# A gated attention layer: the opening's load order and the last four tiles' normalisation are rearranged

**Profile.** One profiled execution on the slowest core, in us unless ns is written; L12 is line 12 of the kernel. 1 busy time (PEld: TensorE's weight loads), 2 busy tenths in 40 slices (PEclk: granted clock), 3 DMA queues, 4 the chain that ended last, 5 costly groups with the idle time before them and its releaser, 6 DMA issues.

```text
span 514.9 us, 10005 instructions; the slowest of 8 cores (509.0 to 514.9 us)
## 1 busy us (share of the span) xinstructions
PE 486.0 (94%) x3361; PEld 242.7 (47%) x3417; DVE 316.5 (61%) x468; ACT 326.3 (63%) x555; POOL 173.3 (34%) x221
## 2 busy tenths in 40 slices
PE   4789998899999999999999999999999999999994
PEld 1657553344554445444454445444454445444441
DVE  0757874573486457562694637763586547856776
ACT  1444346785769576867668665866569665737843
POOL 0320231471325212560226410372115833344114
PEclk8789999799999999999999999999999999999998
DMA  7999699039313921476224830557024421130125
GB/s 200 323 329 332 191 198 299 32 32 250 129 44 121 215 108 48 145 151 155 83 91 157 201 127 1 204 108 262 1 83 158 89 83 63 50 135 2 43 82 205
DMA packets 44115, 71.16 MB, mean 138 GB/s; under 512 B 27552, under 2 KB 27680, under 8 KB 44064
## 3 DMA queue, kind: packets, MB, share of 16 engines
q1 hardware_dynamic: 42768, 68.37, 44.0%
q0 software_dynamic: 1152, 2.10, 2.8%
q10 hardware_dynamic: 144, 0.05, 0.1%
HBM read 49.53 MB, written 16.78 MB: 129 GB/s over the span
## 4 chain that ended last, share of the span: by engine, by line
PE 88%; ACT 3%; issue 3%; DMA 2%; DVE 2%; POOL 0%; DVEq 0%; SPq 0%; POOLq 0%; ACTq 0%
PE pp L580 43%; PE pp L849 20%; PE pp L653 8%; PE pp L788 3%; PE pp L622 3%; DMA xa<-x 2%; PE pp L740 2%; PE pp L783 2%; PE pp L564 2%; PE pp L637 1%; PE pp L698 1%; PE pp L745 1%; PE pp L547 1%; PE pp L923 1%; ACT PT L751 1%
## 5 line engine op out<-in xcount | busy, mean ns | idle before, releaser
L580 PE MATMUL pp<-xT,w_fm 128*128 128x512 bf16 x1025 | 234.2, 381 | 3.3 <-issue 1.1
L580 PEld LDWEIGHTS pp<-xT,w_fm 128*128 128x128 bf16 x1056 | 102.2, 98 | 124.7 <-issue 4.9
L849 PE MATMUL pp<-w_out_bf,mixT 128*128 128x512 bf16 x490 | 116.7, 384 | 2.5 <-issue 1.8
L841 POOL TENSOR_TENSOR xe<-xe,bout_sb 128x1024 f32<-128x1024 f32 x28 | 66.7, 2384 | 90.1 <-DVE mixT L709 24.9
L849 PEld LDWEIGHTS pp<-w_out_bf,mixT 128*128 128x128 bf16 x512 | 48.7, 99 | 58.9 <-issue 4.1
L853 DVE TENSOR_TENSOR xe<-pp,xe 128x512 f32<-128x512 f32 x56 | 38.4, 687 | 36.0 <-PE pp L849 34.0
L751 ACT ACTIVATE PT<-pp 128x1536 bf16<-128x1536 f32 x32 | 46.3, 1446 | 18.7 <-PE pp L745 18.6
L653 PE MATMUL pp<-w_vs,xT 128*128 128x512 bf16 x222 | 51.5, 379 | 0.1
L864 DVE SCALAR_TENSOR_TENSOR xe<-xe,st_fr,gf_sb 128x1024 f32<-128x1024 f32 x28 | 36.5, 1303 | 13.0 <-POOL st_fr L862 11.3
L858 ACT ACTIVATE junk<-xe 128x1024 bf16<-128x1024 f32 x28 | 29.7, 1060 | 21.9 <-DVE xe L853 21.0
L808 ACT ACTIVATE LR<-pp,esink 128x128 f32<-128x128 f32 x128 | 36.4, 374 | 10.5 <-PE pp L788 10.5
(11 more groups left out here) (90 smaller groups left out, 572.5 us busy)
## 6 DMA issues: line engine op xcount, KB each, us to landing
xa<-x SPq DMA_DIRECT2D x32, 512.0 KB, 7.0
xe<-x SPq DMA_DIRECT2D x28, 512.0 KB, 3.6
out<-xe SPq DMA_DIRECT2D x28, 512.0 KB, 2.8
xe<-w_in SPq DMA_DIRECT2D x12, 512.0 KB, 12.1
mixT<-w_in SPq DMA_DIRECT2D x10, 512.0 KB, 13.7
w_out_bf<-w_out POOLq DMA_DIRECT2D x8, 256.0 KB, 10.8
out<-xa SPq DMA_DIRECT2D x3, 512.0 KB, 2.8
LR<-sgu_wT SPq DMA_DIRECT2D x1, 512.0 KB, 10.2
```

Source lines behind the costliest of these rows:

```text
L580: ins = e.matmul(bank(h), lhsT=w_fm[:, FM.index(cb), k, :], rhs=xT[:, xb, k, :], start=(k == 0), stop=(k == 7))
L841: G.op("pool", lambda e: e.tensor_tensor(out=buf[:, s, :], in0=buf[:, s, :], in1=bout[:], op=ALU.add), reads=["c_bout"], writes=[key], cos ...
L849: ins = e.matmul(bank(h), lhsT=mixT[:, mb, ec, tt * 128:(tt + 1) * 128], rhs=w_out[:, ec, cols], start=(ec == 0), stop=(ec == 7))
```

**Old kernel.**

- time, median of 3 runs: 513.61 us (513.36 to 514.09)
- the profiled execution: time, span of its slowest core: 516.48 us, 514.9 us
- PE busy: 486.0 us (94%), 3,361 matmuls
- ACT, DVE, POOL busy: 326.3, 316.5, 173.3 us
- L580, projection matmuls of 512 columns: 234.2 us busy, x1025
- L923, stirring matmuls, x16 and then 8 more: 9.2 us in the first 60 us
- the 8 cores' spans: 509.0 to 514.9 us
- DMA rate over the first 60 us: 174 to 341 GB/s in stretches of 10 us

**Task.**

```
h = rmsnorm(x, norm_g)                              # x: (8, 4096, 1024) f32
proj = h @ w_in + b_in                              # 2816 columns
q, k, v, z_a, u_s, v_s, z_s = split(proj, [512,128,128,512,512,512,512])
attn = banded_sink_attention(q, k, v, sinks) * silu(z_a)      # window 128, 8 query heads, 2 kv heads
sgu  = gelu(u_s) * (tril(w_s) @ layernorm(gelu(v_s)) + b_s) * silu(z_s)   # chunks of 128 positions
x = x + concat(attn, sgu) @ w_out + b_out
out = rmsnorm(x, final_norm_g)
```

**Change tried.**

- The 22 blocks are stored in one tile `w_all` and numbered and loaded as u, v_s, z_s, z_a, q, k, v. Loads and the earliest operations get no jitter. x of stage 0 is issued in order, then the blocks; x of stage 1 goes behind blocks 17 to 20; small constants have fixed places in the stream.
- The four u blocks, instead of the q blocks, are multiplied tile by tile in stage 0. The first stirring run has 32 matmuls instead of 16.
- For the last four tiles, square sum, root (as exp(-0.5 ln)) and adding of parts run on ScalarE; for the last three, gf is multiplied in before the row factor is known, and the row factor is applied by VectorE and ScalarE side by side. The last tile's output matmuls come in groups of 512, 256 and 256 columns.

```diff
-CB_Q, CB_K, CB_V, CB_U, CB_VS, CB_ZS, CB_ZA = 0, 4, 5, 6, 10, 14, 18
+CB_U, CB_VS, CB_ZS, CB_ZA, CB_Q, CB_K, CB_V = 0, 4, 8, 12, 16, 20, 21
-X1_AFTER = (6, 7, 8, 9)
-STIR = (16, 3)
+X1_AFTER = (18, 19, 20, 21)
+W_OUT_AFTER = 19
+SMALL_AFTER = {"bvs": 0, "pb": 4, "wT": 8, "bsB": 9}
+STIR = (32, 3)
+OPENING = -0.5
+LAST = {4: ((512, 512), (None, None), 0), 3: ((512, 512), ("pool", "pool"), 512), 2: ((512, 512), ("pool", "pool"), 512),
+        1: ((512, 256, 256), ("dve", "dve", "dve"), 640)}
...
-            o.prio += JITTER * rng.uniform(-1.0, 1.0) if seed else 0.0
+            by = JITTER * rng.uniform(-1.0, 1.0) if seed else 0.0
+            o.prio += by if o.prio > OPENING and o.dsem is None else 0.0
...
         def load_xa(st, tt):
-            after = [w_op[X1_AFTER[tt] - 1]] if st == 1 else [w_op[NCB - 1]] if st == 2 else ()
+            after = [w_op[X1_AFTER[tt] - 1]] if st == 1 else [w_op[NCB - 1]] if st == 2 else [x_op[0, tt - 1]] if tt else ()
...
             if st == 0 and cb < CB_K:
-                return q_first(cb, dst, key, prio)
+            first = st == 0 and cb in range(CB_U, CB_U + 4)
+            if first:
+                by_tile(cb, h, prio)
...
+        def finish_part(n, y, mem, key, old, v0, i, cols, width, final, by):
+            s, par = n % 4, n % 2
+            sq, rest = st_ms[:, par, i:i + 1], st_fm[:, s:s + 1]
+            G.op("act", lambda e: e.activation(out=junk[:, cols], in_=y, func=AF.Square, accum_out=sq),
+                 reads=[key + (i,)], writes=["junk", ("ms", par, i)], cost=0.3 + 0.45 * width / 512, prio=v0 - 0.5)
+            if not final:
+                G.op("act", lambda e: e.activation(out=rest, in_=sq, func=AF.Identity, scale=1.0 / D, bias=rest if i else eps_t[:, 0:1]),
...
+            else:
+                for kw in (dict(in_=sq, func=AF.Ln, scale=1.0 / D, bias=rest), dict(in_=st_fr[:, s:s + 1], func=AF.Exp, scale=-0.5)):
+                    G.op("act", lambda e, kw=kw: e.activation(out=st_fr[:, s:s + 1], **kw), reads=[("ms", par, i), ("fm", s)], writes=[("fr", s)],
...
+            if by is not None:
+                G.op(by, lambda e: e.tensor_tensor(out=mem, in0=y, in1=gf[:, cols], op=ALU.mult), reads=[key + (i,), "c_gf"],
...
+        def finish_end(n, y, mem, key, v0, parts, by, split):
...
+            for i, (eng, cols) in enumerate((("dve", slice(0, split)), ("act", slice(split, D)))):
...
+                G.op(eng, fn, reads=[("fr", s)] + [("last", n, k) for k in range(parts)], writes=[("end", n, i)], cost=0.55, prio=v0 - 0.55,
+                     port=eng == "dve")
+                G.op("sp" if eng == "dve" or n < NT - 1 else "act",
+                     lambda e, cols=cols: e.dma_start(out=out_d[n * 128:(n + 1) * 128, cols], in_=mem[:, cols]),
...
-            load_const([("LR", 0), ("LR", 1)], stage_w, wT_d, eng="sp", kb=512, prio=-0.95, after=[w_op[21]])
+            small([("LR", 0), ("LR", 1)], stage_w, wT_d, "wT", 512)
```

More of the change, by code:

```diff
@@ L397, in sem @@
             return es.enter_context(nc.semaphore(name))
[L399 to L401 removed]
+        w_all = sb("w_all", [128, NCB, 8, 128], BF16)
         w_out = sb("w_out_bf", [128, 8, D], BF16)
@@ L426, in build_program @@
         pb = sb("pack_b_sb", [128, PB_W], F32)
-        gcol, bias_fm = pa[:, PA_G:PA_G + 8], pa[:, PA_BIAS:PA_BIAS + 17]
+        gcol = pa[:, PA_G:PA_G + 8]
+        bias_fm = pa[:, PA_BIAS:PA_BIAS + NCB]
         ident = pa[:, PA_ID:PA_W].bitcast(BF16)
@@ L434, in build_program @@
         nh = sb("neghalf", [128, 4], F32)
+        eps_t = sb("eps_t", [128, 1], F32)
         dmy = sb("dmy", [128, 2], F32)
@@ L470, in warm @@
             return lambda e: e.activation(out=dmy[:, 1:2], in_=dmy[:, 0:1], func=func)
+        w_op, x_op = {}, {}
         def load_xa(st, tt):
-            after = [w_op[X1_AFTER[tt] - 1]] if st == 1 else [w_op[NCB - 1]] if st == 2 else ()
+            after = [w_op[X1_AFTER[tt] - 1]] if st == 1 else [w_op[NCB - 1]] if st == 2 else [x_op[0, tt - 1]] if tt else ()
             o = G.op("sp", lambda e: e.dma_start(out=xa[:, tt, :], in_=x_d[(4 * st + tt) * 128:(4 * st + tt + 1) * 128, :]),
-                 reads=[("w_out", 7)] if st == 2 else [], writes=[("xa", tt)], cost=0.5, dsem=d_xa[tt], kb=512, prio=st - 1.5 + 0.01 * tt, after=after)
-            if st == 1:
+                     reads=[("w_out", 7)] if st == 2 else [], writes=[("xa", tt)], cost=0.5, dsem=d_xa[tt], kb=512,
+                     prio=st - 1.5 + 0.01 * tt, after=after)
+            if st == 1 and X1_AFTER[tt] < NCB:
                 w_op[X1_AFTER[tt]].after += (o,)
+            x_op[st, tt] = o
         for tt in range(4):
@@ L483, in build_program @@
         G.op("pool", lambda e: e.memset(nh[:], -0.5), writes=["nh"], prio=-9)
+        G.op("pool", lambda e: e.memset(eps_t[:], EPS), writes=["eps"], prio=-9)
         G.op("pool", lambda e: e.memset(dmy[:], 1.0), writes=["dmy"], prio=-9)
@@ L494, in load_w @@
             if i < 4:
-                stage, key, s = xe[:, i, :], [("xe", i)], d_xe[i]
+                stage, key, sm = xe[:, i, :], [("xe", i)], d_xe[i]
             else:
-                stage, key, s = mix32[:, (i - 4) * D:(i - 3) * D], [("mst", i - 4)], d_st[i - 4]
-            o = G.op("sp", lambda e: e.dma_start(out=stage, in_=win_d[cb]), writes=key, cost=0.5, dsem=s, kb=512,
-                     prio=-1.4 + 0.01 * cb, after=[w_op[cb - 1]] if cb else ())
+                stage, key, sm = mix32[:, (i - 4) * D:(i - 3) * D], [("mst", i - 4)], d_st[i - 4]
+            o = G.op("sp", lambda e: e.dma_start(out=stage, in_=win_d[cb]), writes=key, cost=0.5, dsem=sm, kb=512,
+                     prio=-1.4 + 0.01 * cb, after=[w_op[cb - 1] if cb else x_op[0, 3]])
             w_op[cb] = o
[L501 to L507, removed]
+            dst, src = w_all[:, cb, :, :], stage.rearrange("p (k c) -> p k c", k=8)
             gb = gcol.unsqueeze(2).to_broadcast([128, 8, 128])
@@ L556, in transpose_x, with by_tile @@
             return made
-        def q_first(cb, dst, key, prio):
-            h = Bank("Q")
+        def by_tile(cb, h, prio):
             for tt in range(4):
@@ L563, in mm @@
                     for k in range(8):
-                        ins = e.matmul(bank(h)[:, tt * 128:(tt + 1) * 128], lhsT=w_fm[:, FM.index(cb), k, :],
+                        ins = e.matmul(bank(h)[:, tt * 128:(tt + 1) * 128], lhsT=w_all[:, cb, k, :],
                                        rhs=xT[:, 0, k, tt * 128:(tt + 1) * 128], start=(k == 0), stop=(k == 7))
                     return ins
-                G.op("pe", mm, reads=[("xT", 0, tt), ("w", cb)], writes=[("q0", cb, tt)], cost=0.47, alloc=() if tt else [h],
+                G.op("pe", mm, reads=[("xT", 0, tt), ("w", cb)], writes=[("u0", cb, tt)], cost=0.47, alloc=() if tt else [h],
                      uses=[h] if tt else (), prio=prio, mode="full")
[L569 to L572, removed]
         def fm_group(st, cb, dst, key, func, prio):
-            h = Bank("P")
+            first = st == 0 and cb in range(CB_U, CB_U + 4)
+            h = Bank("Q" if first else "P")
             xb = st % 2
@@ L579, in mm @@
                 for k in range(8):
-                    ins = e.matmul(bank(h), lhsT=w_fm[:, FM.index(cb), k, :], rhs=xT[:, xb, k, :], start=(k == 0), stop=(k == 7))
+                    ins = e.matmul(bank(h), lhsT=w_all[:, cb, k, :], rhs=xT[:, xb, k, :], start=(k == 0), stop=(k == 7))
                 return ins
             ph = None if func is None else 3 * st + (PH_GELU if func == AF.Gelu else PH_SILU)
-            if st == 0 and cb < CB_K:
-                return q_first(cb, dst, key, prio)
             pre = st == NS - 1 and func == AF.Silu
-            G.op("pe", mm, reads=[("xT", xb, t) for t in range(4)] + [("w", cb)], cost=1.73, alloc=[h], prio=prio, mode="full",
-                 gate=None if pre else ph)
-            bias = bias_fm[:, FM.index(cb):FM.index(cb) + 1]
+            if first:
+                by_tile(cb, h, prio)
+            else:
+                G.op("pe", mm, reads=[("xT", xb, t) for t in range(4)] + [("w", cb)], cost=1.73, alloc=[h], prio=prio, mode="full",
+                     gate=None if pre else ph)
+            bias = bias_fm[:, cb:cb + 1]
             if pre:
@@ L594, in fm_group @@
                 else:
-                    mem, old = w_fm[:, i - 4, :, :].rearrange("p a b -> p (a b)"), [("w", CB_Q + i - 4)]
+                    mem, old = w_all[:, CB_Q + i - 4, :, :].rearrange("p a b -> p (a b)"), [("w", CB_Q + i - 4)]
                 mem = mem.bitcast(F32)
@@ L606, in fm_group @@
             else:
-                G.op("act", lambda e: e.activation(out=dst, in_=bank(h), func=func, bias=bias), uses=[h], reads=["c_biasfm"],
+                G.op("act", lambda e: e.activation(out=dst, in_=bank(h), func=func, bias=bias), uses=[h],
+                     reads=["c_biasfm"] + ([("u0", cb, tt) for tt in range(4)] if first else []),
                      writes=[key], cost=0.69, prio=prio - 0.3, phase=ph)
```

(81 more changed lines are left out.)

15 lines of the change are left out of this document (6 added, 9 removed).

**Predicted.** The prediction took TensorE to set the time, busy 486.0 of 514.9 us, with useful matmul time lost in opening and tail. It summed 4 + 3 - 1 + 1.5 = 7.5 us, so 513.6 becomes 506.1 us, range 502.5 to 511.0.

**Outcome.** The kernel now needs 0.78% less time.

The changed kernel took 509.42 us (median of 4 executions, 508.71 to 509.76) against 513.49 us (4, 512.64 to 514.09) for the kernel before: ratio 0.9922, 95% interval 0.9905 to 0.9938, so 4.1 us less. Executions in which the cores of one die ran at a lower clock are left out.

A forecast was written before the change was run, and what follows sets the result against it.

The forecast's parts named there:

- The start brings 4 us: Opening: x in order lands tile 0 about 4 us sooner; dense start near 15 us instead of 20, worth 4 us.
- Moving the x of stage 1 back brings 3 us from 30 to 40 us: From 30 to 40 us: with that x behind block 17, weights arrive fast enough for TensorE, worth 3 us.
- 1 us for constants and casts: Opening: small constants ahead of block 10 and the casts on VectorE give back about 1 us.
- The tail brings 1.5 us: After the last matmul: shorter last steps save 1.9 us, less some queueing on ScalarE, leaving 1.5 us.
- The strongest way to the other side: 40 to 60 us: late stage 0 attention, casts starving TensorE at half clock lose 10 us, ending near 516; slower: 0.08.
- The shortening that the sum was made of: Tail: 256-column last group 0.6 us, ScalarE steps replacing GpSimd 0.6, row scale shared by two engines 0.7; together 1.9.

**Why the prediction was right in direction and half in size.**

The forecast was 506.1 us, between 502.5 and 511.0; measured were 509.4 us, 4.1 less than before, where 7.5 less had been forecast.

The main cause of the 4.1 us: TensorE loses less time in the first 120 us, 23.6 instead of 26.6 us (median of the cores, counted from weight loads), and 0.7 us less from 120 to 480 us. Two places make the 3 us (medians of parts don't add up exactly): the first 20 us lose 16.0 instead of 18.3 us, and the attention of stage 0 loses 3.7 instead of 6.0 us and no longer drops TensorE's clock, which before stood at 0.50 between 88 and 92 us on core 3. Between the two nothing is won (3.6 us lost before, 3.8 after).

What in the change does it is shown in part. The x of stage 1, loaded late, leaves projections of stage 1 to fill the attention's gaps: put alone into the kernel before, it brought the attention's loss from 6.0 to 0.8 us, lost 4.5 us more ahead of it, and saved 1.3 us; with an ordered start as well it saved 2.0. Put early again in the changed kernel, the x cost 9.2 us, but there the attention lost only 1.0 us and the stretch from 20 us until the attention 15.8 instead of 3.8: with the new block order the late x guards the opening rather than the attention. The sum is narrow: with another seed for the scheduler's jitter the changed kernel took 520.3 us and the kernel before 517.3 and 518.1. So the gain in time belongs to this order of the work and not to the idea of the change, and that its sign was forecast rightly is in part luck.

Point by point:

- "The start brings 4 us: the first tile's chain ends near 11 us, and dense weight matmuls begin near 15." Too large; the first 20 us lose 16.0 instead of 18.3 us. The first half held: the first transposes start at 10.9 us instead of 14.7 (median of the cores). The second did not: the first weight matmul starts at 18.0 us, before at 17.1, since the first cast stands behind all tiles of x in VectorE's fixed order (on core 7 the third tile's square waited until 12.22 us and the first cast started at 17.46). I took one tile's chain for the path; the path is that of the last tile and the cast behind it. And with the start alone changed in the kernel before, the time rose by 2.6 to 515.8 us: the 2.9 us won in the first 20 us were lost again from 20 to 60, and 2.3 more from 80 to 100.
- "Moving the x of stage 1 back brings 3 us from 30 to 40 us, less 1 us for constants and casts." Wrong in its place, and the low busy share of that window was read from core 0, the slowest of its execution: 7.89 of 10 us, where the other seven cores had 8.5 to 10.0. From 20 to 40 us 0.9 us were won, and from 40 to 60 2.4 lost again; counted until the attention, nothing came of it. The step that failed: I asked whether the weights keep up with TensorE, not what TensorE would have to do while they come, with the x of stage 1 late. The 1 us for constants and casts was not measured alone.
- What the sum lacked: the attention of stage 0, 2.3 us less lost, and standing about 15 us earlier. The window from 80 to 100 us of core 0, with 16.03 busy us of 20 and a clock of 0.83, was in the trace of before; I had weighed only the first 60 us and the end.
- "The tail brings 1.5 us." It brought at most about half of that: 509.4 us with it and 509.5 with the old tail put back, and 0.7 us in the traces from the last matmul to the end (7.50 instead of 8.22). The shortening that the sum was made of is there: against the old tail in the same kernel, the last work of ScalarE or VectorE ends 3.95 us behind the last matmul instead of 5.81, 1.9 us sooner. But from there to the end it is 1.1 us longer (3.55 instead of 2.41): the last two writes go out within 0.04 us of each other on two queues, where with the old tail the first of them was ahead. And ScalarE, which now has squares, roots and half of the scaling, was busy with the tile before when the last square could have begun.
- "The strongest way to the other side: casts starve TensorE at half clock from 40 to 60 us." It did not come with this order, and came almost word for word with seed 301: one wait of 10.2 us for a cast from 36.4 to 46.6 us on core 3, a clock of 0.50 behind it, and 520.3 us instead of the 516 named.

Left open: how the 2 us or so between the kernel with ordered start and late x (511.8 us) and the changed kernel (509.4 us) divide between the block order, the places of the constants, the tail and the drawing of the order, and how large the spread over many seeds is; two for each kernel give only its least size.

**What to carry to other kernels.**

Work that is ready early is worth most where the busiest engine would otherwise wait on a chain: before spending it to close a gap in the opening, look for the thin stretch later that it fills, and count both. Read TensorE's windows over the whole first pass with the granted clock beside them, for a thin stretch can cost twice, once in idle time and once at half clock behind it. When the work moves, cut the count where a phase of the work begins and ends, and not at fixed times, or a loss that has only moved looks won in one window and lost in another. Where a scheduler with random priorities orders the work, time a change with more than one seed: here one other seed turned a gain of 4 us into a loss of 2 to 3.

**What the runs showed that was not expected.**

- In this kernel the large holes of TensorE behind the start are mostly followed by half clock: 4.57 busy of 8 us, then 0.50 (no single wait in it over 1.9 us); a wait of 5.4 us, then 0.51; one of 10.2 us, then 0.50. Not always: on core 2 of the kernel before 4.43 busy of 8 us passed at 1.00. Smaller ones passed too: the changed kernel, whose longest wait behind the first 20 us is 1.5 us on core 3, shows 1.00 in every window of 4 us from 20 to 100 us there, also at 2.49 busy of 4 us. Over the kernel the mean clock rose from about 0.981 to 0.995.
- Four loads of x, issued in order within 1.8 us, do not land so close together: on core 7 of the changed kernel the squares that waited for the first three tiles of x started at 4.84, 7.76 and 12.22 us.
- With two last writes of 320 and 192 KB, issued together from two queues, the span ended 3.10 us after the last issue; with two of 256 KB issued one after the other from one queue, 2.15 us after it (medians of the cores). In the first case nearly all 512 KB were still to be moved then, in the second the first write was under way. The Trainium skill ("DMA: Bandwidth & Descriptors", section "Issuing engines are not separate DMA queues") says that DMAs started by different engines run on the same 16 DMA engines and interleave; the trace agrees in so far as nothing was won by the second queue.
